# State-space chunks: step sizes multiplied into the decays head by head

## What was changed

The product `xd` of GpSimd and its buffers go. The diagonal matmul takes the turned values `xt` as they are, and the step sizes are multiplied into `decay` instead, in the weighing on VectorE. The step size belongs to a token and a head, so the single operation over 8 heads becomes 8 operations `scalar_tensor_tensor`, each with a column of `dtt` as its scalar. The wait of ScalarE before it overwrites `xt` is on `diag_p` instead of `xd_c`.

```diff
-        xr, xd, dx = (several(n, [P, SH, HD], 2) for n in ("xr", "xd", "dx"))
+        xr, dx = (several(n, [P, SH, HD], 2) for n in ("xr", "dx"))
...
                             pe.wait_ge(S["scores_c"], m + 1)
-                            pe.wait_ge(S["xd_c"], m + 1)
...
                             for h in range(SH):
-                                mm = nc.tensor.matmul(diag_ps[d][:, h], decay[d][:, h], xd[d][:, h], start=True, stop=True)
+                                mm = nc.tensor.matmul(diag_ps[d][:, h], decay[d][:, h], xt[g % 2][:, c, h * HD:(h + 1) * HD], start=True, stop=True)
...
-                        act.wait_ge(S["xd_c"], (g - 1) * MIXED)
+                        act.wait_ge(S["diag_p"], (g - 1) * MIXED)
...
-                        if w >= FIRST:
-                            if m >= 2:
-                                pool.wait_ge(S["diag_p"], m - 1)
-                            nc.gpsimd.tensor_tensor(xd[d][:], xc, columns(dtt, c, g, d, HD), ALU.mult).then_inc(S["xd_c"], 1)
-                            if d == 0:
...
+                        if w >= FIRST and d == 0:
...
-                    V.tensor_tensor(decay[d][:], decay[d][:], cb[d][:, c - SCC, :].rearrange("p (o t) -> p o t", o=1)
-                                    .to_broadcast([P, SH, SC]), ALU.mult).then_inc(S["scores_c"], 1)
+                    for h in range(SH):
+                        i = g * SH + d * (SG * SH) + h
+                        op = V.scalar_tensor_tensor(out=decay[d][:, h], in0=decay[d][:, h], scalar=dtt[:, c, i:i + 1], in1=cb[d][:, c - SCC, :],
+                                                    op0=ALU.mult, op1=ALU.mult)
+                    op.then_inc(S["scores_c"], 1)
```

More of the change, by code:

```diff
@@ L2881, in ssd_groups @@
         names = ([f"loaded{g}" for g in range(SG)] + [f"rows{s}" for s in range(SLOTS)] + [f"stored{s}" for s in range(4)] +
-                 ["filled", "emptied", "shifted_c", "exp_c", "last_c", "cb_c", "scores_c", "xr_c", "xd_c", "dx_c",
+                 ["filled", "emptied", "shifted_c", "exp_c", "last_c", "cb_c", "scores_c", "xr_c", "dx_c",
                   "off_p", "diag_p", "grow_p", "state_c", "off_c", "y0_c", "y_c", "mask_loaded", "skip_loaded"])
@@ L3057, in _ @@
                             nc.gpsimd.tensor_tensor(xr[d][:], xc, columns(drt, c, g, d, HD), ALU.mult).then_inc(S["xr_c"], 1)
-                        if w >= FIRST:
-                            if m >= 2:
-                                pool.wait_ge(S["diag_p"], m - 1)
-                            nc.gpsimd.tensor_tensor(xd[d][:], xc, columns(dtt, c, g, d, HD), ALU.mult).then_inc(S["xd_c"], 1)
-                            if d == 0:
[L3063 to L3066, removed]
+                        if w >= FIRST and d == 0:
+                            if m >= 4:
+                                pool.wait_ge(S["y_c"], m // 2 - 1)
+                            heads = skip[:, g * SH:(g + 1) * SH].rearrange("p (h o) -> p h o", o=1).to_broadcast([P, SH, HD])
+                            nc.gpsimd.tensor_tensor(dx[m // 2 % 2][:], xc, heads, ALU.mult).then_inc(S["dx_c"], 1)
             @block.vector
```

## The computation

```python
def ssd_chunked(x, bm, dt, cm, s0, with_output, a_coef):
    ...
    acum = jnp.cumsum(dt * a_coef, axis=2)
    a_last = acum[:, :, -1]
    xdt = x * dt[..., None]
    states = jnp.einsum('bclgn,bclgh,bclghp->bcghpn', bm, jnp.exp(a_last[:, :, None] - acum), xdt)
    ...
    y_off = jnp.einsum('bclgn,bcghpn->bclghp', cm, s_prev) * jnp.exp(acum)[..., None]
    ...
    decay = jnp.exp(jnp.where(tri, seg, -jnp.inf))
    cb = jnp.einsum('bclgn,bcsgn->bcgls', cm, bm)
    y_diag = jnp.einsum('bcgls,bcghls,bcsghp->bclghp', cb, decay, xdt)
    return (y_diag + y_off).reshape((bsz, t) + x.shape[3:]), s_final
```

## The kernel as it stood

| what | before |
|---|---|
| time, median of 3 runs | 4969.69 us (4960.22 to 4970.28) |
| the profiled execution: time, span | 4966.82 us, 4965.0 us |
| busy over the whole span: TensorE, VectorE, ScalarE, GpSimd | 4337.8, 2267.7, 1468.5, 583.1 us |
| granted TensorE clock, mean of the span | 0.91 of full speed |

### One profiled run, no edit

One profiled execution on the slowest core, in us unless ns is written; L12 is line 12 of the kernel. 1 busy time (PEld: TensorE's weight loads), 2 busy tenths in 40 slices (PEclk: granted clock), 3 DMA queues, 4 the chain that ended last, 5 costly groups with the idle time before them and its releaser, 6 DMA issues. The chain is left out here.

```text
span 4965.0 us, 85885 instructions
## 1 busy us (share of the span) xinstructions
PE 4337.8 (87%) x36008; PEld 3728.3 (75%) x36008; DVE 2267.7 (46%) x3574; ACT 1468.5 (30%) x2484; POOL 583.1 (12%) x750
## 2 busy tenths in 40 slices
PE   6697799999978669888997959699999995859999
PEld 5554588888854468877996849588888884558998
DVE  4454443335444634435444332443335853854443
ACT  2254321213234312213222222331213333633222
POOL 2011100001101422211001001000001112530000
PEclk8898999999998789989997965699999997869999
DMA  4446322222356822213332332422122344633332
GB/s 167 141 130 206 119 60 66 58 66 73 119 181 199 304 71 59 48 47 117 94 98 65 109 101 69 157 60 68 57 67 61 111 126 136 179 132 102 94 98 73
DMA packets 682739, 532.13 MB, mean 107 GB/s; under 512 B 129213, under 2 KB 605633, under 8 KB 682400
## 3 DMA queue, kind: packets, MB, share of 16 engines
q1 hardware_dynamic: 657712, 453.89, 30.4%
q0 software_dynamic: 24688, 73.30, 4.2%
HBM read 442.98 MB, written 84.11 MB: 106 GB/s over the span
## 5 line engine op out<-in xcount | busy, mean ns | idle before, releaser
L87 PE MATMUL acc<-h_hi,w_hi 128*128 128x258 f32 (+2 forms) x4416 | 1401.9, 317 | 44.5 <-DVE w_lo L450 32.5
L89 PE MATMUL acc<-h_hi,w_lo 128*128 128x258 f32 (+2 forms) x4416 | 1398.5, 317 | 0.0
L88 PE MATMUL acc<-h_lo,w_hi 128*128 128x258 f32 (+2 forms) x4416 | 1396.8, 316 | 0.0
L87 PEld LDWEIGHTS acc<-h_hi,w_hi 128*128 128x128 f32 x4416 | 832.9, 189 | 110.6 <-DVE w_lo L450 33.8
L88 PEld LDWEIGHTS acc<-h_lo,w_hi 128*128 128x128 f32 x4416 | 833.7, 189 | 60.6 <-issue 0.5
L89 PEld LDWEIGHTS acc<-h_hi,w_lo 128*128 128x128 f32 x4416 | 833.2, 189 | 59.0
L337 ACT CAST w_hi<-staged 128x1024 fp32r<-128x1024 f32 (+1 forms) x414 | 407.3, 1028 | 483.8 <-PE acc L89 388.2
L450 DVE TENSOR_TENSOR w_lo<-staged,w_hi 128x1024 fp32r<-128x1024 f32 (+1 forms) x414 | 487.2, 1215 | 131.7 <-ACT w_hi L337 129.0
L491 DVE COPY offset<-acc 128x2 f32<-128x2 f32 x276 | 43.7, 158 | 927.6 <-PE acc L89 924.6
L87 PE MATMUL acc<-hidden_hi,w_hi 128*128 128x512 f32 (+1 forms) x1200 | 419.8, 350 | 44.6 <-DVE hidden_lo L583 43.4
L88 PE MATMUL acc<-hidden_lo,w_hi 128*128 128x512 f32 (+1 forms) x1200 | 419.3, 349 | 0.0
(11 more groups left out here) (472 smaller groups left out, 6454.3 us busy)
## 6 DMA issues: line engine op xcount, KB each, us to landing
staged<-in_w_ffn_in SPq DMA_DIRECT2D x88, 512.0 KB, 4.7
staged<-in_ffn_w_in SPq DMA_DIRECT2D x88, 512.0 KB, 4.5
wmod<-in_w_mod SPq DMA_DIRECT2D x8, 3072.0 KB, 11.0
wmod<-in_mod_w SPq DMA_DIRECT2D x8, 3072.0 KB, 13.1
wmod<-in_mod_w SPq DMA_DIRECT2D x16, 1536.0 KB, 10.2
staged<-in_ssd_w_in SPq DMA_DIRECT2D x42, 512.0 KB, 4.4
rows<-acum SPq DMA_DIRECT2D x40, 512.0 KB, 5.5
wmod<-in_w_mod SPq DMA_DIRECT2D x8, 2048.0 KB, 8.6
```

What stands on the lines that cost most here:

```text
L87: nc.tensor.matmul(out, w[0], x[0], start=start, stop=False)
L88: nc.tensor.matmul(out, w[0], x[1], start=False, stop=False)
L89: return nc.tensor.matmul(out, w[1], x[0], start=False, stop=stop)
```

## Measured

Run time went up by 0.64%.

The changed kernel is slower. It took 4996.53 us (median of 4 runs, 4994.6 to 5000.22) against 4968.58 us for the kernel before (median of 4). The ratio of the times is 1.0064, with a 95% interval of 1.0052 to 1.0076: 28 us, or 0.64%. That is 29.1 us, so the whole loss lies in the scan of chunks.

A forecast was written before the change was run, and what follows sets the result against it. The prediction took VectorE to bound the scan of chunks: +25 us for the weighing, -2 us for the addition of dx, perhaps 6 us taken up by idle time, about +17 us. It forecast 4986 us, range 4971 to 5004.

The forecast's parts named there:

- VectorE binds, and added time comes out almost whole: Scan over chunks: VectorE is nearly full, 158.2 of 182 us, and issues in fixed order, so added time shows almost whole.
- The removed GpSimd product (xd, the values times the step sizes) was not on the path: GpSimd in the scan: loses 32 products of 1,220 ns, 39.0 us, none of it on the path.
- The length of eight operations: Weighing on VectorE: eight operations of 128 elements at 0.27 us each, 2.1 us, against 1.22 us for the undisturbed single one.
- The disturbance by GpSimd: Weighing on VectorE: with a third of GpSimd's work gone, 0.25 us of disturbance per item was kept.
- The addition of dx is disturbed less: Addition of dx, 926 ns mean: less disturbed by GpSimd, -2 us.
- VectorE's idle time takes up 6 us: VectorE in the scan: of its 24 idle us, perhaps 6 take up part of the added time.
- 25 us for the weighing: Weighing on VectorE: 2.4 us per item against 1.6 us, 32 times, +25 us.

## Review

### Why the prediction was right, and which term of it was too small

The kernel became 28 us slower (ratio 1.0064), and slower by about 17 us was forecast. The main cause is that the change puts eight short operations in place of one on VectorE, the engine that binds the scan of chunks. The step sizes need a scalar for each head, so one weighing of 1,024 elements, 1.22 us undisturbed, became eight of 128, 2.18 us. Over 32 items that is 30.7 us. With GpSimd's products taken out of the scan altogether, so that nothing else differed, the kernel with eight operations took 26.5 us longer than the kernel with one, and its stretch from the first weighing to the last was 30.6 us longer.

Not all of the 0.96 us per item need be the number of operations. Plain two-input operations of 128 columns, which the kernel before has in another stage (with PSUM for one input and the output), take 288 ns and start 0.20 us apart, where these operations with a scalar take 344 ns and start 0.26 us apart. By that, eight plain ones would take about 1.7 us: as an estimate, about half of the 0.96 us comes from the number and half from the form with a scalar. No kernel with eight plain ones was run, so the division is not shown.

Point by point:

- **VectorE binds, and added time comes out almost whole: right.** From the start of the first weighing to the end of the last, VectorE's busy time rose from 156.1 to 188.3 us, and the stretch from 178.5 to 207.6 us.
- **The removed GpSimd product (xd, the values times the step sizes) was not on the path: right, but removing it was worth something.** With xd gone and the weighing left as one operation the kernel ran 13 us faster than before. The gain is not GpSimd's 39 us of work; it is the disturbance that the work caused on VectorE, where the weighing's mean fell from 1,614 to 1,290 ns and that of the addition of dx from 926 to 692 ns, 14.1 us together. In the kernel before, a GpSimd product was running at the start of 23 of the 32 weighings; without xd it was 5.
- **The length of eight operations: right.** I scaled it from the eight state updates of 64 elements, which issue in 1.61 us and are of the same form, and came to 2.1 us; 2.18 us was measured.
- **The disturbance by GpSimd: this term was too small, and its direction wrong.** I argued that with a third of GpSimd's work gone the weighing would be disturbed less, and kept 0.25 us per item, 8 us in all; before it was 12.7 us (the weighing's mean of 1,614 ns less the 1,218 ns without GpSimd products, 32 times). It became 17.7 us, 0.55 us per item. A product that starts during one long operation waits behind it: in the kernel with one weighing operation and no xd, dx takes 1,394 ns (1,040 left alone) and the weighings lose only 2.3 us. Between eight short operations there are seven more places where a product can slip in, and then the next operation waits for it: dx takes 1,070 ns, and a set of eight grows from 2.18 to 2.97 us. The same products disturbed the weighing by 2.3 us when it was one operation and by 17.7 us when it was eight, and not because more of them met it: 18 started within a weighing and 7 were running when one began in the first case, 20 and 8 in the second. With all GpSimd products taken out, the changed kernel came down from a ratio of 1.0064 to the kernel before to one of 1.0028, or 18 us.
- **The addition of dx is disturbed less: right, slightly more.** It fell from 926 to 692 ns, 3.7 us in all, where I had 2 us.
- **VectorE's idle time takes up 6 us: it took up 3 us** (22.4 to 19.4 us).

With the measured sizes the sum closes: 30.7 us for the eight operations and 5.0 us more disturbance (17.7 less 12.7), less 3.7 us for the addition of dx and 3 us of idle time, are 29 us; the stretch grew by 29.1 us and the kernel by 28. The forecast's 17 us is short mainly by the disturbance, which was to fall by 5 us (12.7 to 8) and rose by 5, and by 2.6 us for the length of the eight operations; its 25 us for the weighing were rounded up from 23.6.

The Trainium skill, page "SBUF — State Buffer", section "Who interferes with whom", says that a VectorE instruction with two inputs in SBUF (the on-chip memory that holds the operands) contends with a GpSimd instruction that reads SBUF, and that whichever comes first keeps the shared port while the other blocks. The trace agrees: the weighing and, in the kernel before, the addition of dx (926 ns against 692), with both inputs in SBUF, are stretched, while the state update, which has one input in PSUM (the memory of TensorE's results), stays at 265 to 282 ns in the changed kernel, where 14 of its 32 sets of eight ran beside a GpSimd product:

```profile
L3103 DVE SCALAR_TENSOR_TENSOR state<-state,last,grow_ps x256: 265/270/282, 4194.5 to 4401.5; 128x64 f32<-128x64 f32 x128
```

What the runs add is what follows for an operation that is cut in pieces: a product of GpSimd can come between any two of them, and then costs VectorE about 0.79 us, where one that started within the single operation cost it nothing.

### What to carry to other kernels

The operation used here takes one scalar for each token, so that 8 heads cost 8 operations: count the operations on the engine that binds, not the products saved on an engine that waits. Where VectorE operations with two SBUF inputs run beside GpSimd products that read SBUF, look at which starts first: here a product that started within one long operation waited, while one that started within a set of short ones made VectorE wait. So a split can cost twice, here 30.7 us for the operations and 5.0 us for more disturbance. Work taken from an idle engine can still pay, if its operations were in the way of the one that binds: dropping xd with the weighing left whole was worth 13 us.

### What the runs showed of the hardware that was not expected

The size of the turn-about: the same 56 GpSimd products cost the weighings 2.3 us or 17.7 us, as they met 32 long VectorE operations or 256 short ones, though nearly as many started within a weighing (18 and 20).

TensorE's granted clock also differed, though TensorE did the same work in the scan. The clock is recorded at two levels, full speed (2.4 GHz) and half of it (1.2 GHz), and the mean over the stretch from the first weighing to the last was 0.94 of full speed in the kernel with one weighing operation and no GpSimd product, 0.86 in the kernel before, and 0.81 in the changed kernel. In these three TensorE's weight loads waited 34.9, 41.4 and 60.8 us for the weighings. More waiting does not always go with a lower clock: with eight operations and xd kept the wait was 76.0 us and the clock 0.83. The lower clock is not what made the changed kernel slower, as far as can be seen: a slower TensorE could cost time here only by making VectorE wait, and VectorE's idle time fell from 22.4 to 19.4 us. No run separates the two.
